# RWKV and MoE block: the diagonal 32x32 blocks of all triangular inverses made ahead by VectorE

**Profiler page.** The page is one execution under the profiler, slowest core; times in us unless marked ns, Lnnn a source line. Parts: engine busy times, 40 slices in busy tenths (PEclk is TensorE's granted clock), DMA queues, the critical chain, the costliest instruction groups (busy, mean ns, idle before and its releaser), DMA issues.

```text
span 1801.6 us, 23073 instructions
## 1 busy us (share of the span) xinstructions
PE 1709.2 (95%) x7962; PEld 1339.8 (74%) x7962; DVE 1216.2 (68%) x913; ACT 960.2 (53%) x795; POOL 402.4 (22%) x191
## 2 busy tenths in 40 slices
PE   7999999999997699999999999999999999999993
PEld 3445488887855478888888888888888888888882
DVE  2034433334123778998899889888988998898882
ACT  2200131322310256777776777667777767776671
POOL 1000101011010002233224222422332242224221
PEclk9999895867888599999999999999999999999996
DMA  8012200000033379999999999999999999999984
GB/s 339 0 29 84 56 2 0 0 0 0 1 121 132 117 299 375 386 385 386 385 382 385 383 394 381 385 382 383 384 388 385 385 382 383 391 383 385 382 340 118
DMA packets 94601, 471.78 MB, mean 262 GB/s; under 512 B 9485, under 2 KB 13197, under 8 KB 61742
## 3 DMA queue, kind: packets, MB, share of 16 engines
q1 hardware_dynamic: 83886, 436.66, 61.2%
q0 software_dynamic: 9360, 34.08, 7.2%
q10 hardware_dynamic: 1328, 0.67, 0.2%
HBM read 447.26 MB, written 24.12 MB: 262 GB/s over the span
## 4 chain that ended last, share of the span: by engine, by line
PE 63%; DVE 1%; DMA 1%; ACT 0%; issue 0%; POOL 0%; POOLq 0%; ACTq 0%; DVEq 0%
PE PS L1464 58%; PE PS L1438 3%; PE PS L1457 2%; DVE w_lo L1599 1%; DMA h_rows<-y_out,index_out 0%; DVE ring L1655 0%; DMA x_rows<-xn_rows,index 0%; DMA ring<-h_rows 0%; ACT w_hi L1523 0%; POOL stat L1425 0%; ACT x_hi L1530 0%; POOLq L1342 0%; DVE hid L1612 0%; DVE x_lo L1604 0%; DVE hid L1619 0%
## 5 line engine op out<-in xcount | busy, mean ns | idle before, releaser
L1599 DVE TENSOR_TENSOR w_lo<-ring,w_hi 128x2048 fp32r<-128x2048 f32 x384 | 853.9, 2285 | 83.0 <-ACT w_hi L1523 83.0
L1523 ACT ACTIVATE w_hi<-ring 128x2048 fp32r<-128x2048 f32 x384 | 710.1, 1912 | 39.6 <-issue 26.6
L1407 POOL DMA_INDIRECT h_rows<-y_out,index_out x32 | 298.9, 9342 | 436.8 <-ACT y_out L1547 436.8
L1464 PE MATMUL PS<-w_hi,x_hi 128*128 128x512 f32 x1024 | 279.3, 395 | 0.7 <-DVE w_lo L1599 0.7
L1464 PE MATMUL PS<-w_hi,x_lo 128*128 128x512 f32 x1024 | 276.3, 392 | 0.0
L1464 PE MATMUL PS<-w_lo,x_hi 128*128 128x512 f32 x1024 | 275.2, 391 | 0.0
L1464 PEld LDWEIGHTS PS<-w_hi,x_lo 128*128 128x128 f32 x1024 | 193.3, 189 | 41.5
L1464 PEld LDWEIGHTS PS<-w_lo,x_hi 128*128 128x128 f32 x1024 | 193.0, 189 | 41.3
L1464 PEld LDWEIGHTS PS<-w_hi,x_hi 128*128 128x128 f32 x1024 | 190.9, 189 | 40.1 <-DVE w_lo L1599 1.4
L1464 PE MATMUL PS<-w_hi,a_hi 128*128 128x512 f32 x512 | 161.6, 397 | 4.9 <-DVE a_lo L1608 4.9
L1464 PE MATMUL PS<-w_hi,a_lo 128*128 128x512 f32 x512 | 158.6, 391 | 0.0
(11 more groups left out here) (284 smaller groups left out, 1747.4 us busy)
## 6 DMA issues: line engine op xcount, KB each, us to landing
ring<-in_moe_w SPq DMA_DIRECT2D x384, 1024.0 KB, 7.9
ring<-in_w_in SPq DMA_DIRECT2D x8, 768.0 KB, 18.4
arena<-in_w_in SPq DMA_DIRECT2D x8, 512.0 KB, 11.5
arena<-in_w_out SPq DMA_DIRECT2D x1, 4096.0 KB, 14.9
x_t<-in_x SPq DMA_DIRECT2D x6, 512.0 KB, 5.7
ring<-h_rows SPq DMA_DIRECT2D x4, 512.0 KB, 5.3
out_rows<-ring SPq DMA_DIRECT2D x4, 512.0 KB, 2.6
icT<-in_x SPq DMA_DIRECT2D x2, 512.0 KB, 7.0
```

The lines of the kernel that those rows point to most:

```text
L1407: nc.gpsimd.indirect_dma_start(h_dram, bass.IndirectOffsetOnAxis(index_out[:, :], 0), y_out[:, :], None, compute_op=ALU.add).then_inc(sem( ...
L1464: m = pe.matmul(out[:, q * 512:(q + 1) * 512], x, w[:, q * 512:(q + 1) * 512], start=start and x is hi and w is wh, stop=stop and w is wl, ...
L1523: nc.scalar.activation(w_hi[:, c % RING, :], ring[:, c % RING, :], ACT.Copy).then_inc(sem("high"), 5 if end else 1)
L1599: nc.vector.tensor_tensor(w_lo[:, s, :], ring[:, s, :], w_hi[:, s, :].bitcast(F32), ALU.subtract) \
```

**Old kernel.**

- median of three runs: 1798.3 us (1792.63 to 1815.01)
- the profiled execution: 1803.43 us
- its span, first to last instruction: 1801.6 us
- TensorE busy: 95% of the span
- VectorE busy: 68%
- ScalarE busy: 53%
- granted TensorE clock, mean: 0.936 of 2.4 GHz

**Reference program.**

```python
def step(state, inp):
    r_t, w_t, k_t, v_t, a_t, b_t = inp
    sa = jnp.einsum('bhvk,bhk->bhv', state, a_t)
    state = (state * w_t[:, :, None, :] + sa[..., None] * b_t[:, :, None, :]
             + v_t[..., None] * k_t[:, :, None, :])
    return state, jnp.einsum('bhvk,bhk->bhv', state, r_t)
...
xs = (seq_first(r), seq_first(decay), seq_first(k), seq_first(v),
      seq_first(-kk), seq_first(kk * iclr))
_, y = lax.scan(step, state0, xs)
```

**Patch.** It makes the 32x32 diagonal blocks of all 32 inverses (4 chunks, 8 heads) ahead of the chunk loop. Four blocks lie on each diagonal, so there are 128 blocks, one for each partition. For each chunk TensorE computes the decays (`early_decays`) and eight 128x128 products (`early_products`) once more, with ScalarE and VectorE making the operands, and VectorE masks the diagonal blocks out of PSUM (`early_blocks`). SyncE carries them through DRAM so that each block lies in one partition. `invert` solves them all at once in 31 steps of two VectorE operations, SyncE carries the result back through DRAM into `t_blocks`, and `products` spreads it into `tb`. Two levels (32, 64) are left for each chunk. The projections stand in another order: k, u, v of the SGU, r, v; the SGU's normalisation comes after the early blocks. The operands and the blocks lie where k's weights were. Semaphores are joined; that changes which loads a wait covers (`sgu_in` now covers six transfers).

```diff
-LEVELS = 6
+B0 = 32
+NB0 = C // B0
+LEVELS = 2
...
 # sync
+        blocks = [t.rearrange("(i j h) (s t) -> i j s h t", i=NB0, j=NT, s=B0) for t in block_dram]
+        for j in range(NT):
+            sp.wait_ge(sem("early_blocks"), j + 1)
+            for i in range(NB0):
+                sp.dma_start(blocks[0][i, j], block_in[B0 * i:B0 * i + B0, j]).then_inc(sem("blocks_out"), 16)
+        sp.wait_ge(sem("blocks_out"), 16 * NT * NB0)
+        sp.dma_start(block_A.rearrange("p s t -> p (s t)"), block_dram[0]).then_inc(sem("blocks_in"), 16)
+        sp.wait_ge(sem("filled"), 10 + 3 * NF)
+        sp.dma_start(wsT, a["sgu_wT"]).then_inc(sem("sgu_in"), 16)
...
         sp.wait_ge(sem("sgu_out"), NF)
         sp.dma_start(w_out, w_out_d).then_inc(sem("w_out_in"), 16)
+        sp.wait_ge(sem("inverted"), B0 - 1)
+        sp.dma_start(block_dram[1], block_T.rearrange("p t c -> p (t c)")).then_inc(sem("blocks_out"), 16)
+        sp.wait_ge(sem("blocks_out"), 16 * (NT * NB0 + 1))
+        for i in range(NB0):
+            src = block_dram[1][i * NT * H:(i + 1) * NT * H, :].rearrange("m (t c) -> t m c", t=B0)
+            sp.dma_start(t_blocks[B0 * i:B0 * i + B0].rearrange("p j h c -> p (j h) c"), src).then_inc(sem("blocks_in"), 16)
...
 # tensor
+        def early_decays(j):
+            if j:
+                pe.wait_ge(sem("early_blocks"), j)
+            else:
+                pe.wait_ge(sem("kk_scaled"), NF)
+                pe.wait_ge(sem("emptied"), 10)
+            decays(sgN[:, j, :], 6).then_inc(sem("early_cw"), 1)
+        def early_products(j):
+            pe.wait_ge(sem("early_prep"), j + 1)
+            for h in range(H):
+                p0, n = HD * (h % 2), h // 2
+                m = pe.matmul(PS[:, 6 + h % 2, n * C:(n + 1) * C], f(early_b)[p0:p0 + HD, n, :], f(early_a)[p0:p0 + HD, n, :],
+                              start=True, stop=True, skip_group_check=True)
+            m.then_inc(sem("early_ab"), 1)
...
+        project_rows(0)
+        early_decays(0)
+        for j in range(NT - 1):
+            project_rows(j + 1)
+            early_products(j)
+            early_decays(j + 1)
+        pe.wait_ge(sem("w_rv_in"), 2 * 16 * KD)
+        project(w_r, 0)
+        early_products(NT - 1)
+        project(w_r, 1)
+        mix_positions(0)
+        project(w_r, 2)
+        mix_positions(1)
+        project(w_r, 3)
+        project(w_v, 0)
+        project(w_v, 1)
+        mix_positions(2)
+        project(w_v, 2)
+        mix_positions(3)
+        project(w_v, 3)
+        log_decays()
...
 # scalar
+        def early_exps(j):
+            act.wait_ge(sem("early_cw"), j + 1)
...
+            nc.scalar.activation(f(early_ex), cw[:, :, C:2 * C], ACT.Exp)
+            nc.scalar.activation(f(early_inv), cw[:, :, 0:C], ACT.Exp, scale=-1.0).then_inc(sem("early_exps"), 1)
...
 # vector
+        def early_blocks(j):
...
+            nc.vector.scalar_tensor_tensor(f(early_a), kkT[:, :, tokens], -1.0, f(early_ex), ALU.mult, ALU.mult)
+            step(nc.vector.tensor_tensor(f(early_b), kkT[:, :, tokens], icT[:, :, tokens], ALU.mult))
+            nc.vector.tensor_tensor(early_b, early_b, early_inv, ALU.mult).then_inc(sem("early_prep"), 1)
+            dve.wait_ge(sem("early_ab"), j + 1)
+            for i in range(NB0):
...
+                m = nc.vector.tensor_tensor(block_in[rows_, j].rearrange("p (n q) t -> p n q t", q=2), got, below, ALU.mult)
+            m.then_inc(sem("early_blocks"), 1)
+        def invert():
+            dve.wait_ge(sem("blocks_in"), 16)
+            step(nc.vector.memset(block_T, 0.0))
...
+            for k in range(B0 - 1):
+                n, m = B0 - 1 - k, k + 1
+                tmp = block_tmp[:, 0:n * m].rearrange("p (t c) -> p t c", t=n)
+                step(nc.vector.tensor_tensor(tmp, block_A[:, k, k + 1:B0].rearrange("p (t o) -> p t o", o=1).broadcast_to([P, n, m]),
+                                              block_T[:, k:k + 1, 0:m].broadcast_to([P, n, m]), ALU.mult))
+                nc.vector.tensor_tensor(block_T[:, k + 1:B0, 0:m], block_T[:, k + 1:B0, 0:m], tmp, ALU.add).then_inc(sem("inverted"), 1)
+                dve.wait_ge(sem("inverted"), k + 1)
+        dve.wait_ge(sem("sgu_in"), 96)
...
+        mix(0, 0, 22)
+        mix(0, 1, 22)
+        position_gate(0)
+        mix(0, 2, 22)
+        position_gate(1)
+        invert()
+        mix(0, 3, 22)
+        mix(2, 0, 26)
+        position_gate(2)
+        mix(2, 1, 26)
+        mix(2, 2, 26)
+        position_gate(3)
+        mix(2, 3, 26)
...
         def products(j):
-            step = Chain(dve, sem("dve_inverse"), j * 2)
             for h in range(H):
                 dve.wait_ge(sem("ab"), j * H + h + 1)
                 nc.vector.tensor_tensor(am[:, h, :], PS[:, AB_BANKS[h % 4], :], cst[:, CST["mask"]], ALU.mult).then_inc(sem("am_done"), 1)
-                if h % 4 == 3:
...
-                    step(nc.vector.tensor_tensor(u4, am[:, 4 * g:4 * g + 4, 0:C], l1, ALU.mult))
-                    nc.vector.tensor_tensor(u4, u4, i1, ALU.add).then_inc(sem("u_init"), 1)
             for g in range(2):
-                dve.wait_ge(sem("t_turned"), j * 2 + g + 1)
-                nc.vector.tensor_copy(tb[:, 4 * g:4 * g + 4, :].rearrange("p h t -> p (h t)"), PS[:, 4 + g, :]).then_inc(sem("t_done"), 1)
-            for l in range(2):
-                grow(j, l)
...
+                nc.vector.tensor_tensor(t4, mine.rearrange("p h (o c) -> p h o c", o=1).broadcast_to([P, 4, NB0, B0]),
+                                        cst[:, CST["in_block"]].rearrange("p (h i c) -> p h i c", h=1, c=1).broadcast_to([P, 4, NB0, B0]),
+                                        ALU.mult).then_inc(sem("t_done"), 1)
+            grow(j, 0)
...
         start_state(0)
         dve.wait_ge(sem("sgu_moved"), 1)
+        dve.wait_ge(sem("blocks_in"), 16 * (NB0 + 1))
         products(0)
```

More of the change, by code:

```diff
@@ L105, in constants @@
     for l in range(LEVELS):
-        b = 2 << l
+        b = B0 << l
         col = np.arange(HD)
@@ L201, in first_half @@
     am, place = lent(flat, place, H, 4 * C)
+    early = flat[:, 0:KD * SG]
+    early_ex, early_inv, early_a, early_b = (early[:, i * SG:(i + 1) * SG] for i in range(4))
+    block_in = early[:, 4 * SG:4 * SG + NT * H * B0].rearrange("p (j h t) -> p j h t", j=NT, h=H)
+    block_T = early[:, 4 * SG:4 * SG + B0 * B0].rearrange("p (t c) -> p t c", t=B0)
+    block_A = early[:, 6 * SG:6 * SG + B0 * B0].rearrange("p (s t) -> p s t", s=B0)
+    block_tmp = early_ex
     sgt, place = lent(flat, place, SG)
@@ L335, in first_half, with one @@
     block = st.enter_context(nc.Block())
+    def one(j):
+        return slice(j, j + 1) if isinstance(j, int) else bass.ds(j, 1)
     def f(t):
@@ L509, in _, with project, project_rows @@
             pe.matmul(bank(), tw[:, j * P:(j + 1) * P], lora_w2[:, :], start=True, stop=True).then_inc(sem("filled"), 1)
[L510 to L511 removed]
+        def project(w, n):
             out = bank()
             for k in range(KD):
[L514 removed]
+                m = pe.matmul(out, w[:, k, n * P:(n + 1) * P], hnT[:, k, now], start=(k == 0), stop=(k == KD - 1))
             m.then_inc(sem("filled"), 1)
[L516 removed]
+        def project_rows(j):
             out = bank()
@@ L521, in _, with decays @@
             m.then_inc(sem("filled"), 1)
-        pe.wait_ge(sem("w_rkv_in"), 16 * KD)
+        def decays(sg, b):
+            for n in range(NF):
+                m = pe.matmul(PS[:, b + n // 2, (n % 2) * 2 * C:(n % 2 + 1) * 2 * C], sg[:, n * P:(n + 1) * P],
+                              cst[:, CST["tri"]], start=True, stop=True, skip_group_check=True)
+            return m
         def log_decays(before=None):
@@ L696, in outputs @@
         def outputs(j, last=False):
-            for l in range(2, LEVELS):
+            for l in range(1, LEVELS):
                 level(j, l)
@@ L1008, in _ @@
+        dve.wait_ge(sem("sgu_in"), 96)
+        for j in range(NT):
+            dve.wait_ge(sem("emptied"), 10 + 2 * NF + j + 1)
             step(nc.vector.bn_stats(bnst, vN[:, j, :]))
```

246 lines of the change are left out of this document (124 added, 122 removed).

**Outcome.** The kernel now needs 2.8% less time.

| | before | after |
|---|---|---|
| median of four runs | 1795.47 us (1788.15 to 1815.01) | 1745.84 us (1739.14 to 1746.66) |
| ratio, 95% interval | | 0.9722 (0.9677 to 0.9768) |
| profiled execution, span | 1803.43, 1801.6 us | 1745.11, 1743.1 us |
| start of the experts' loop | 620.11 us | 563.73 us |

The kernel is 2.8% faster, 49.6 us by the medians and 58.3 by the two profiled executions. The forecast was 1748. I take the start of the experts' loop as the first turn of `x_rows` on TensorE; up to there the new kernel gains 56.4 us, and the chain of waits runs behind it through TensorE as in the earlier trace rows. Ratios go by executions in the fast state: one of E1's four took 2849.55 us at a mean granted clock of 0.55 and is left out of them, as is one of 1811.93 us of the kernel before.

A forecast was written before the change was run, and what follows sets the result against it. TensorE was taken to bound the projections and a chain of levels through TensorE, ScalarE and VectorE the chunks; 58 us later evacuation, less 12 in the first chunk and 96 in three passes, gave -50: 1748 us, range 1728 to 1806.

The forecast's parts named there:

- What bounds: Up to the experts' loop at 614 us: TensorE bounds the projections, levels form a chain; moving that start moves the end equally.
- Added on TensorE: In front of the chunks: decays 7.6 us, early products 4.8, waits for masks 5.7, clock falls 4; other engines' work covered.
- The wait for the layer norm: Ahead of the position products: parameters queue behind block transfers, TensorE idles 21 us plus 3 for the clock; products at 204.
- The inversion: VectorE, behind the second position gate: 62 operations, 23.8 us, 25 with memsets, covered by projections except 2 us on TensorE.
- The way back: Blocks through DRAM behind w_out: write 15.7 us, loads 8 (5 to 20); first evacuation at 278 us, 58 later (48 to 75).
- rival C: Block transfers: a 128-byte packet takes 80 ns, not 20; evacuation 78 us later, sum 1768 us; chance 0.12.
- The rule on small packets: Block transfers: under 512 B the engine reads, modifies and writes; doubled small-packet time would make the sum 5 to 7 us worse.
- First chunk: First evacuation to the products behind the levels, 38.7 us before: gain 19.6 or 7.7 by clock, taken as 12.
- A pass of the loop: Chunk loop: clock stays up without the 2.20 us wait; 43.4 us instead of 76.1, 96 us over three passes.
- What follows the loop: Behind the chunk loop up to the experts' start: the same list, taken as unchanged.
- The sum: Whole kernel: 58 - 12 - 96 = -50 us, giving 1753 us profiled and 1748 us as median, 2.8% faster.

The follow-up runs named there:

- E1: Kernel before, all six levels kept; VectorE's four inverse-start operations moved behind all eight evacuations, TensorE's first turn behind the value products: 1764.06 us, ratio 0.9859.
- E3: Changed kernel with the SGU's parameters ahead of the last chunk's block transfers in SyncE's list: 1729.51 us, ratio 0.9662.
- E6: Changed kernel with 30 of the inversion's 31 steps left out, so its blocks are no inverses: 1736.15 us, ratio 0.9654.
- E4: Changed kernel with w_out moved behind the return of the inverted blocks in SyncE's list: 1730.56 us, ratio 0.9669.
- The second profile: The changed kernel, unchanged, profiled once more: 1740.68 us in this execution.
- E2: Changed kernel with a wait of the old kind put back ahead of the bonus products, behind the fourth evacuation: 1765.99 us, ratio 0.986.
- E8: E5 plus another order of projections, early blocks, layer norm and inversion, and x's last two tiles loaded ahead of the experts' weights: 1701.00 us, ratio 0.9459.
- E5: Changed kernel with both SyncE moves, parameters ahead of the last block transfers and w_out behind the blocks' return: 1719.35 us, ratio 0.9556.

**Why the prediction was right, point by point.**

- **What bounds.** Right. The gain up to the experts' loop is the gain of the whole, within 2 us.
- **Added on TensorE.** 7.6 + 4.8 + 5.7 + 4 us were forecast. Decays 11.1 in all (7.7 and 3.5 for two falls of the clock), products 4 x 1.16, waits 5.5: 21.2 against 22.1. Nothing else showed: the cover of 7 us projections held.
- **The wait for the layer norm.** 21 us idle forecast, 19.17 measured; position products at 202.56 against 204. E3 shows the cause.
- **The inversion.** 62 operations from 217.81 to 241.15 us, 23.3 against 23.8. It cost 3 us (E6), not 2: besides TensorE's wait of 1.32 it held up VectorE's mixes ahead of the fourth gate, which came at 250.1 and released SyncE. The forecast had the gate at 253.5. The log decays began at 253.45, forecast 257.5.
- **The way back.** The write landed 14.8 us after its issue against 15.7, the loads took 5.5 against 8. For the loads, E4's stretch gives 0.518 x 9.4 x 16 = 77.9 us of packets, less the same 20 for the big ones, over 4176: 14 ns for a packet of 128 B, where I had 20, and rival C 80. The evacuation came 50.5 us later, not 58. The term mis-sized is this one, made of 3.4 us for the gate, 0.9 for the write, 2.5 for the loads.
- **The rule on small packets.** The 128-byte writes to DRAM, which no row had shown, landed 1.6 us after issue, and their 1088 packets took 8.7% of 16 engines for 9 us, 11.5 ns each: cheaper than the 128-byte loads. So the forecast's 20 ns were not doubled. By the byte the small packets are still dear: the write of 128 packets of 4 KB in E4 took 20.6 us of engine time (41.6% of 16 engines from 241 to 244.1 us), 0.16 us each or 5 ns for 128 B, so packets of 128 B took 2.3 times (written) and 2.8 times (loaded) as long. With that the trace agrees with the Trainium skill, "DMA: Bandwidth & Descriptors", section Specifications, that full rate wants 512 B or more; whether a read and a modification are part of it these runs cannot tell. In the sum it did not matter, as 4096 such packets spread over 16 engines are 3.6 us.
- **First chunk.** 27.8 us from evacuation to L776, a gain of 10.9 against 12, behind 7.50 us of idle time and not the 15 that the forecast names. The second profile has 21.8 us, a gain of 16.9. So both ends of the range that I gave, 7.7 and 19.6, stand for something real: the clock is not settled there, and that 12 came so near is partly luck.
- **A pass of the loop.** 43.4 forecast, 41.8 to 42.0 measured (41.7 to 43.6 over all profiles with this loop unchanged): z at 31.6 (32.2) and 10.2 for two levels and the turn of y (11.2). 101 us in three passes instead of 96. The clock stayed up. E1 shows that taking the wait away is enough for that, E2 that putting one back is enough to lose it in most passes but not in each. The Trainium skill, "TensorE: Matmul & The Clock Gate", section HAM oscillation, tells of a loop whose waits put the clock down in every pass; the old kernel is in it, the changed kernel is not, and E2 is in between.
- **What follows the loop.** This step missed. I had it unchanged; it lost 5.1 us (424.36 to 563.73, against 485.80 to 620.11). The third tile of x reached VectorE 21.9 us after the first load of experts' weights was issued (467.56) instead of 18.8 (530.46); that load was issued 1.5 us sooner behind the loop, so 1.7 us of the 3.2 remain. From the third tile's addition to the fourth's it is 18.90 us instead of 15.58, 3.3 more: TensorE had waited longer for the tile and ran what followed at half clock. Its row there, in the kernel before and in the changed one:

```profile
555.00 1.97 PE L772 MATMUL PS<-pvT 128*128 128x32 f32 x16 [1.12 <-DVE pvT L1169]
```

```profile
495.26 2.97 PE L843 MATMUL PS<-pvT 128*128 128x32 f32 x16 [4.28 <-DVE pvT L1293]
```

The 21.9 us are 22 in all versions of the changed kernel but E8, and 18.7 in all of the old one. The cure is shown by E8. Why the tile lands 3 us later stays open; the rate was the same (371 and 375 GB/s), but 8.1 MB had been moved since that issue when VectorE began, instead of 7.0.

The sum: 50.5 - 10.9 - 101.1 + 5.1 = -56.4 us, forecast -50. Against the medians it is 49.6, since the profiled execution of the kernel before lies 8 us above its median and that of the changed one at its own. The number 1748 is therefore nearer to 1745.84 than its terms were, and that part is luck: the evacuation was forecast 7.5 us too late, the first chunk's gain 1 too large, the loop 5 too long, the tail 5 too short, and 8 us lie between the old kernel's profiled execution and its median.

**What to carry to other kernels.**

Read a loop's clock before its levels: a wait of 1 to 2 us that puts TensorE's clock down cost 10 to 14 us in a pass of the profiles here, and moving four operations of VectorE behind its evacuations got that back without the rewrite (E1: 1764 us, 26 of the 50 us by the medians). Work made ahead of a loop pays in the queues it joins: two moves in SyncE's list, which leave the arithmetic as it is, gave 26 us more (E5), and with the order in front and two loads ahead of bulk weights the same idea ends at 1701 (E8), 5.4% below the kernel before. For each transfer that is added, ask what 4 MB or what wait stands ahead of it.

**What the runs showed of the hardware that I had not expected.**

The granted clock at one place of one unchanged program is not always the same: behind 7.50 and 7.14 us of idle time the first chunk's levels ran once 8.48 us apart and once 4.81. And in E2 a wait of 1.14 us put it down where one of 1.62 us, two passes later, did not. Packets of 128 B cost 11.5 ns written to DRAM and 14 ns read back, and a packet of 4 KB written to DRAM 0.16 us, in stretches of this kernel in which the queue had little else to do.
